# Gathering all but two rows of u of tile 2 ahead of the second block, in a fused two-block transformer kernel

### What does this kernel compute?

```python
def block(t):                       # one tile of 128 tokens
    q = (t @ wq).reshape(PEER_BLOCK, PEER_HEADS, 2, PEER_DQ // 2)
    s = jnp.einsum('tpcd,pckd->tpck', q, sub_keys).astype(jnp.float32)
    ...                             # top 16 sums of two keys for each of 8 heads: idx, top
    g = jax.nn.softmax(top, axis=-1)
    a = jax.nn.gelu(jnp.einsum('tpkd,td->tpk', u[idx], t).astype(jnp.float32), approximate=False)
    return jnp.einsum('tpk,tpkd->td', (g * a).astype(t.dtype), v[idx])
...
# second block, layers 0 and 1 (a short convolution, then windowed attention, each beside a memory attention)
x = x + jnp.concatenate([y_tok, y_mem], axis=-1) @ w_out
h = rmsnorm(x, norm_ffn[i])
x = x + (jax.nn.silu(h @ w_gate[i]) * (h @ w_up[i])) @ w_down[i]
```

### Which lines change?

Ahead of half 0, with the 126 last steps of tile 1's v, come 126 of tile 2's 128 steps of u, where it was 56: seven groups of 18, where it was seven of 8. The order of the gathers mixes the same 18 steps of v into each group. The twelve dots at the beginning of half 0 are now the last two of tile 2 and the first ten of tile 3. Beside half 0 there remain 118 dots, all of tile 3, where there were 60 of tile 2 and 128 of tile 3, and the sums of v of tiles 2 and 3 as before. In the order of gathers, 26 steps of tile 3's u precede the first v of tile 2, where it was 14. The turns by which work is spread over half 0 are counted from the thirteenth late dot, as before.

```diff
-    GROUPS_U, GROUP_U, GROUP_V = 7, 8, 10
+    GROUPS_U, GROUP_U, BESIDE_U, GROUP_V = 7, 18, 8, 10
     EARLY, HEAD = GROUPS_U * GROUP_U, 12
-    AHEAD, STEP, LAG = 14, 3, 5
+    AHEAD, STEP, LAG = 26, 3, 5
...
-        v_next = P - GROUPS_U * (GROUP_U + GROUP_V)
+        v_next = P - GROUPS_U * (BESIDE_U + GROUP_V)
         for j in range(v_next):
             yield "v", 1, j
         for j in range(EARLY):
             yield "u", 2, j
-            yield "v", 1, v_next
-            v_next += 1
+            if j % GROUP_U * BESIDE_U // GROUP_U < (j % GROUP_U + 1) * BESIDE_U // GROUP_U:
+                yield "v", 1, v_next
+                v_next += 1
             if j % GROUP_U == GROUP_U - 1:
...
+    LATE_DOTS = [(2, j) for j in range(EARLY, P)] + [(3, j) for j in range(P)]
+
     def used_at(kind, t, j):
 
-        return TURN[kind, t, j] - TURN["u", 2, EARLY + HEAD] + LAG
+        return TURN[kind, t, j] - TURN[("u", *LATE_DOTS[HEAD])] + LAG
...
             def dots_beside():
-                for j in range(EARLY + HEAD, HK):
-                    yield used_at("u", 2, j)
-                    dot(2, j)
-                for j in range(HK):
-                    yield used_at("u", 3, j)
-                    dot(3, j)
+                for t, j in LATE_DOTS[HEAD:]:
+                    yield used_at("u", t, j)
+                    dot(t, j)
...
-                    for j in range(EARLY, EARLY + 3):
-                        dot(2, j)
+                    for t, j in LATE_DOTS[0:3]:
+                        dot(t, j)
...
-                    for j in range(EARLY + 3, EARLY + 8):
-                        dot(2, j)
+                    for t, j in LATE_DOTS[3:8]:
+                        dot(t, j)
...
-                            dot(2, EARLY + 8 + k // 2)
+                            dot(*LATE_DOTS[8 + k // 2])
```

### What does the profiler show before the change?

The page is one execution under the profiler, slowest core; times in us unless marked ns, Lnnn a source line. Parts: engine busy times, 40 slices in busy tenths (PEclk is TensorE's granted clock), DMA queues, the critical chain, the costliest instruction groups (busy, mean ns, idle before and its releaser), DMA issues.

```text
span 3048.4 us, 43819 instructions
## 1 busy us (share of the span) xinstructions
PE 2399.8 (79%) x16608; PEld 1739.8 (57%) x16608; DVE 1935.1 (63%) x4058; ACT 976.1 (32%) x1694; POOL 1176.1 (39%) x1028
## 2 busy tenths in 40 slices
PE   7898996896055555666675988977999999999998
PEld 4676775555000000111364877733777899996998
DVE  3222866488865655677798777765444576665665
ACT  4444655311000000000222433423433545455544
POOL 0000000066877777777756666566553000000000
PEclk7999998998577767888896999977999999997999
DMA  6232111298999999999998999999999355551564
GB/s 279 98 112 92 50 43 45 98 337 342 325 361 335 343 330 361 374 388 396 356 334 296 360 409 408 407 383 349 368 408 383 125 165 181 182 186 49 162 185 145
DMA packets 218945, 803.92 MB, mean 264 GB/s; under 512 B 24432, under 2 KB 27760, under 8 KB 214768
## 3 DMA queue, kind: packets, MB, share of 16 engines
q0 software_dynamic: 147456, 536.94, 46.7%
q1 hardware_dynamic: 71280, 264.19, 24.4%
HBM read 798.93 MB, written 2.10 MB: 263 GB/s over the span
## 4 chain that ended last, share of the span: by engine, by line
PE 34%; DVE 16%; DMA 13%; issue 10%; POOL 6%; ACT 1%; SPq 0%; DVEq 0%; POOLq 0%; ACTq 0%
DMA pe_ring<-in_v,pe_vidx 8%; PE ps L1773 8%; PE ps L1774 8%; PE ps L1775 8%; DVE pe_ring L2475 7%; PE ps L1713 5%; DMA pe_ring<-in_u,pe_idx 3%; POOL pe_ring L1662 3%; POOL pe_ring L1656 3%; DVE la_w_lo L2523 3%; PE ps L1675 2%; PE ps L1852 1%; PE ps L1878 1%; PE ps L1861 1%; DVE pe_itop L2411 1%
## 5 line engine op out<-in xcount | busy, mean ns | idle before, releaser
L1656 POOL DMA_INDIRECT pe_ring<-in_u,pe_idx x512 | 607.3, 1186 | 922.6 <-DVE pe_idxf L2461 604.3
L2475 DVE CUSTOM_DVE_ANT_0 pe_ring<-pe_ring,pe_htok 128x1024 f32<-128x1024 f32 x512 | 614.0, 1224 | 241.5 <-DMA pe_ring<-in_u,pe_idx 234.9
L1713 PE MATMUL ps<-pe_ring,pe_spot 128*32 128x512 f32 x2048 | 517.7, 755 | 302.8 <-DMA pe_ring<-in_v,pe_vidx 301.6
L1662 POOL DMA_INDIRECT pe_ring<-in_v,pe_vidx x512 | 568.6, 1110 | 241.4 <-issue 134.8
L1773 PE MATMUL ps<-la_h_hi,la_w_hi 128*128 128x256 f32 x1856 | 536.4, 289 | 34.2 <-DVE la_w_lo L2523 26.2
L1775 PE MATMUL ps<-la_h_hi,la_w_lo 128*128 128x256 f32 x1856 | 527.4, 284 | 0.0
L1774 PE MATMUL ps<-la_h_lo,la_w_hi 128*128 128x256 f32 x1856 | 526.5, 284 | 0.0
L2523 DVE TENSOR_TENSOR la_w_lo<-la_w_raw,la_w_hi 128x1024 fp32r<-128x1024 f32 (+1 forms) x368 | 440.0, 1196 | 65.4 <-ACT la_w_hi L2138 63.7
L2138 ACT ACTIVATE la_w_hi<-la_w_raw 128x1024 fp32r<-128x1024 f32 (+1 forms) x368 | 379.4, 1033 | 318.4 <-DMA la_w_raw<-in_down 97.2
L1713 PEld LDWEIGHTS ps<-pe_ring,pe_spot 128*32 128x32 f32 x2048 | 99.2, 125 | 658.3 <-issue 389.9
L1773 PEld LDWEIGHTS ps<-la_h_hi,la_w_hi 128*128 128x128 f32 x1856 | 353.6, 191 | 71.5 <-DVE la_w_lo L2523 38.7
(11 more groups left out here) (346 smaller groups left out, 3286.0 us busy)
## 6 DMA issues: line engine op xcount, KB each, us to landing
la_w_raw<-in_gate SPq DMA_DIRECT2D x88, 512.0 KB, 4.3
la_w_raw<-in_up SPq DMA_DIRECT2D x88, 512.0 KB, 3.8
la_w_raw<-in_down SPq DMA_DIRECT2D x64, 448.0 KB, 6.5
la_w_raw<-in_a_in SPq DMA_DIRECT2D x40, 512.0 KB, 5.1
wring<-in_w_in SPq DMA_DIRECT2D x32, 512.0 KB, 4.7
la_w_raw<-in_down SPq DMA_DIRECT2D x32, 512.0 KB, 4.2
xT<-in_w_mod SPq DMA_DIRECT2D x8, 1024.0 KB, 4.9
hT<-in_w_mod SPq DMA_DIRECT2D x8, 1024.0 KB, 4.8
```

The costliest lines, as they stand in the source:

```text
L1656: pool.indirect_dma_start(ring[:, n % RING, :], None, io["u"], bass.IndirectOffsetOnAxis(idx[:, t, j:j + 1], 0)).then_inc(land[n % RING], 16)
L1662: pool.indirect_dma_start(ring[:, n % RING, :], None, io["v"], bass.IndirectOffsetOnAxis(vidx[:, t % 2, at:at + 1], 0)).then_inc(land[n % ...
L1713: return pe.matmul(ps[PER * grp:PER * grp + PER, half, :], spot[:, j // TOKENS % 2, grp, lo:lo + PER], ring[:, n % RING, half * 512:(half ...
L2475: dve.tensor_tensor_reduce(ring[:, n % RING, :], ring[:, n % RING, :], htok[:, t, :], 1.0, 0.0, ALU.mult, ALU.add, dots[:, t % 2, j:j + 1] ...
```

### What were the times without the change?

| What | Value |
|---|---|
| Time, median of 3 runs | 3049.98 us (3048.23 to 3050.27) |
| The profiled execution: its own time, its span | 3050.21 us, 3048.4 us |
| Busy in the span: TensorE, VectorE, ScalarE, GpSimd | 2399.8, 1935.1, 976.1, 1176.1 us |
| HBM read | 798.93 MB, of it 536.94 MB by the gathers |
| Gathers of u, of v | 512 and 512 |
| Chain that ended last, share of the span | PE 34%, DVE 16%, DMA 13%, issue 10%, POOL 6% |

### What was predicted before the run?

The prediction took DMA to bind ahead of half 0, then VectorE, the gathers and TensorE in turn within half 0. Adding 96 us ahead and giving 90 back made nearly a draw, slightly slower: 3056 us, range 3028 to 3080.

### Did it help?

About level: a run takes 0.38% more time than it did.

| | Before | After |
|---|---|---|
| Median of 31 runs each | 3048.78 us (3028.38 to 3073.37) | 3058.33 us (3045.23 to 3080.43) |
| Ratio, 95% interval | | 1.0038 (1.0022 to 1.0053): 11.6 us (7 to 16) slower |
| Span of the profiled execution | 3048.4 us | 3068.0 us |
| First split of half 0's weights starts | 1497.8 us | 1623.7 us |
| 184 of them later, at half 1's first | 2416.3 us | 2437.4 us |

Stage by stage: from the first gather of tile 2's u to the first split of half 0's weights there were 265.9 us, now 381.9, which is 116.0 more. From that split to the first of half 1 there were 918.6 us, now 813.7, which is 104.9 less. The difference, 11 us, agrees with the measured one.

The account below looks back on a forecast made before the run.

Parts of the forecast that it names:

- 70 gathers at 1.37 us, 96 us: Ahead of half 0: the 70 moved gathers go out at 1.37 us each, so half 0 begins 96 us later.
- has room for 70 dots: Ahead of half 0: VectorE, busy 187 of 250 us, can take in the 70 moved dots of 1.22 us.
- Ahead of half 0 the DMA engines are the bound: Ahead of half 0: the DMA engines set the pace, with share 1.00 at 387 GB/s.
- TensorE's idle time in half 0, 75 us (40, 20 and 15): In half 0: TensorE idles 40 us less before 1700, about 20 less to 2000, about 15 less at the attention at 2000.
- the turns beside half 0: Beside half 0: work shrinks from 444 turns to 384, thinning the gathers by 14%, some 12 MB or 28 us from 1700 to 2000.
- The higher clock, 15 us more: In half 0: TensorE's slow clock, 0.81 before 1700 us and 0.71 around the attention at 2000, rises and gives 15 us.
- The strongest counter-case, 120 us back: In half 0: the late attention past all dots and denser TensorE at full clock recover nearly all idle time; 120 us back, 3026 us.

### Why was the prediction right, and where it was not?

The forecast was 3056 us, slightly slower; 3058.33 was measured, 1.0038 of before. The main cause is as forecast: 70 gathers and dots were moved from one stage that can't hide them to another that can't either. The stage ahead of half 0 grew by 116 us and half 0 shrank by 105. With the 70 steps left out altogether, the stage ahead took 245 us as before the change, half 0 took 818 us as after it, and the kernel 2951 us. Both terms were too small, though, by 20 and 15 us, and their errors nearly cancelled: that the total came within 2 us is in part luck.

- **"70 gathers at 1.37 us, 96 us": mis-sized by 20.** The 70 steps took 116 us, because all 252 gathers of the stage went out at 1.43 us where 182 had gone out at 1.35. The step that failed is that VectorE "has room for 70 dots". It has room in time (257 busy of 361 us), but a dot holds back a gather whose instruction starts on GpSimd while the dot runs (71 of the 73 that started with over 0.2 us of a dot to run). Unheld, a gather takes 0.94 us and a pause of 0.30, so 70 would have cost about 87 us, an estimate; the other 29 are holds, which grew from 19 to 47 us. With the 70 dots cut down to one column, the same gathers took 338 us, 23 less. With instructions as long that read one input from PSUM, they took 343. So it is neither VectorE's time nor the ring slots that it holds, but its second input in SBUF; the 5 us between 338 and 343 are gathers held by the dots that stayed whole.
- **"Ahead of half 0 the DMA engines are the bound": the wrong pacer.** Their share was 1.00, but GpSimd had no free time either: 190 us busy and 55 us of 0.30 us pauses fill the 245. Between two gathers it never paused longer than 0.31 us, so each microsecond for which a dot held an instruction lengthened the stage, and the DMA share fell to 0.97. How soon the DMA engines would bind with no gather held, no run shows.
- **TensorE's idle time in half 0, 75 us (40, 20 and 15): right.** It fell from 143 us to 71, that is by 72: by 42 in the first stretch, 12 in the one that waits for rows of v, 17 around the attention at 2000 us and 1 in the rest. In the first stretch it was mostly VectorE's dots, 44 where 79 had been: with 60 of them cut down in the kernel before and all gathers kept, this stretch fell by 28 us, and TensorE's waits for VectorE's low parts of the weights from 22.5 to 6.3. In the next two stretches both gathers and dots grew fewer, and no run tells which of the two counts. The working had one slip: the turns beside half 0 are 374 after the change (444 less 70), not 384, so the gathers thin by 16% and not 14%.
- **The higher clock, 15 us more: mis-sized by 18.** The same 5721 matmuls of half 0 kept TensorE busy for 775 us before and 742 after, 33 less. The granted clock rose from 0.81 to 0.86 in the first stretch, from 0.96 to 0.99 in the second and from 0.73 to 0.90 around the attention; in the rest it was 0.99 both times, and the 14 us less there are 91 fewer matmuls, done earlier. Busy time times granted clock is 708 us in both, so the 33 us are the clock.
- **The strongest counter-case, 120 us back:** 105 came, with half of the idle time left. Its condition, a late attention past all dots, wasn't met: 33 dots still ran in that stretch, where 54 had.

The lengths of the four stretches fell by 36, 26, 29 and 14 us; they mix idle time, clock and matmuls that moved ahead, so the terms are judged by the sums above.

The sum is +116 - 105 = 11 us, of the 105 72 idle and 33 clock, where the forecast had +96 - 90 = 6.

### What carries over to other kernels?

Moving work out of a crowded stage pays only if the new place has slack on the engine that sets its pace, and a DMA share of 1.00 does not say that the DMA engines set it: add up the issuing engine's busy time and its pauses first. Look at instructions one by one for holds that no semaphore shows, such as a gather that ends a fixed time after another engine's instruction. To tell an engine's time from its operands, put an instruction of the same length with another operand in its place. And part what a stage gains into TensorE's idle time and its busy time for the same matmuls: the second is the clock.

### What was not expected of the hardware?

- A gather issued by GpSimd that starts while VectorE runs a 1.22 us instruction with both inputs in SBUF takes up to 1.99 us for 0.94 and ends 0.81 us after that instruction's end (71 of 73 such gathers ahead of half 0, with more than 0.2 us of a dot to run). In the changed kernel all 322 gathers over 1.1 us end about 0.81 us after such an instruction, a dot or another. With one input in PSUM, in a variant where VectorE's instruction is as long, nothing is held (59 of 59 gathers at 0.94 us). The Trainium skill, SBUF — State Buffer, section "Who interferes with whom", says that a VectorE instruction with two SBUF inputs contends with a GpSimd instruction that reads SBUF, since its second input comes through the read interface that the two share; the trace agrees. A gather's instruction reads its row numbers from SBUF; that it is this reading which waits, no run here shows.
- The same part of the program, about 240 to 300 us, which no kernel here changes, ran at a granted clock of 0.97 before the change and 0.77 after it, so at times at the lower of the two levels (1.2 for 2.4 GHz):

```profile
240.00:300.00 60.00, 53.54 (x400) 43.14 (x397) 11.79 (x28) 21.19 (x48) 0.00 (x0) 0.97 0.25 83
```

  and after the change:

```profile
240.00:300.00 60.00, 51.73 (x329) 38.66 (x330) 11.76 (x34) 19.09 (x46) 0.00 (x0) 0.77 0.24 86
```

  In all seven profiled executions the two go together: with 0.97 there the first gather came at 605 to 607 us (four of them, the kernel before among them), with 0.77 to 0.80 at 621 to 624 (three, the changed kernel among them). What sets it was not tried. That is why stages are compared here by their own lengths and not by the two spans.
